# A two-block sequence model on eight cores: row tiles staggered at the start of the last feed-forward stage

## The diff under test

In the last stage, the transposes of row tile 0 are issued within row tile 1's output products (ahead of its 7th of 8 slices). The first two gate blocks are made by row tiles, 48 matmuls of 128 columns for each block and tile: both blocks for row tile 0 right after the output products, then the transposes of row tile 1, then both blocks for row tile 1. ScalarE and VectorE take a row tile to the end before the next one, and split both first gate blocks' weights ahead of it. The gain vectors, the modulation columns and the x2 rows are loaded in the two stages before, where their products are made too. The Fourier part of y is split by itself, between other steps.

```diff
 # TensorE, last stage
+            def project_rows(f, r):
+                rs = slice(r * P, (r + 1) * P)
+                for i in range(2):
+                    for k in range(KD):
+                        mm = three_products(nc, psg[f][:, i, rs], (wg_hi[:, f, i, k, :], wg_lo[:, f, i, k, :]),
+                                            (h_hi[:, k, rs], h_lo[:, k, rs]), k == 0, k == KD - 1)
+                return mm
+            def turn(r):
+                pe.wait_ge(scaled, r + 1)
+                for k in range(KD):
+                    tr = nc.tensor.transpose(psd[r][:, k * P:(k + 1) * P], xn[:, r, k * P:(k + 1) * P], ident[:, :])
+                tr.then_inc(turned, 1)
             for r in range(RT):
                 for k in range(KD):
+                    if r == 1 and k == TURN_AT:      # 6
+                        turn(0)
                     for n in range(D // NB):
 ...
-            for r in range(RT):
-                pe.wait_ge(scaled, r + 1)
...
+            for f in range(SPLIT_ROWS):              # 2
+                pe.wait_ge(g_los, f + 1)
+                pe.wait_ge(h_los, 1)
+                project_rows(f, 0)
+            turn(1)
             def project(f):
+                if f < SPLIT_ROWS:
+                    pe.wait_ge(h_los, RT)
+                    project_rows(f, 1).then_inc(proj, 1)
+                    return
...
 # ScalarE, last stage
             weights_hi(0)
+            weights_hi(1)
             for r in range(RT):
                 act.wait_ge(mixed, r + 1)
                 root(2 * r, psd[r][:, :], x[:, r, :])
-                if r:
-                    shift_half(r - 1)
                 act.wait_ge(x_made, r + 1)
                 root(2 * r + 1, x[:, r, :], xn[:, r, :])
-            round_off(0)
-            shift_half(1)
-            round_off(1)
-            weights_hi(1)
+                shift_half(r)
+                round_off(r)
...
 # SyncE, last stage
+            load_gates(0)
+            load_gates(1)
+            load_down(0)
+            load_down(1)
+            for f in range(NW, FT):
+                sp.wait_ge(g_los, f - NW + 1)
+                load_gates(f)
+                sp.wait_ge(d_los, f - ND + 1)
+                load_down(f)
                 if f == NW:
...
 # VectorE, the stage before (ssd_outputs)
-            for k in range(3, SPLIT):
-                split(k)
+            split(3)
+            split(4)
             take(1)
-            for c in chunks:
-                scale(c)
-            for c in chunks:
-                lows(c)
+            scale(0)
...
+            minus_hi(nc, y_lo[:, :, 0:KF, :], y[:, :, 0:KF, :], y_hi[:, :, 0:KF, :]).then_inc(f_los, 1)
+            scale(1)
+            lows(0)
+            lows(1)
+            split(5)
+            dve.wait_ge(gains_in, 32)
+            nc.vector.tensor_tensor(gm, *(gain_rows(i).rearrange("p (c e) -> p c e", c=2) for i in range(2)), ALU.mult).then_inc(gains, 1)
```

More of the change, by code:

```diff
@@ L2454, in _ @@
             sp.dma_start(own["gain"][:, :], columns(own["g_ssd"], XR), allow_slow_non_contiguous=True).then_inc(own["gain_in"], 16)
+            for i, name in enumerate(("g_pre", "shift", "scale")):
+                sp.dma_start(own["ncol"][:, i, :], columns(own[name], KD), allow_slow_non_contiguous=True).then_inc(own["cols_in"], 16)
         @block.tensor
@@ L2675, in output_weights_lo, with ssd_outputs @@
                                           in1=w_hi[:, k, :].bitcast(F32), op0=ALU.mult, op1=ALU.subtract)
-def ssd_outputs(nc, dec, hf, hb, own, w_hi, w_lo, y_hi, y_lo, ident, ones):
+def ssd_outputs(nc, dec, hf, hb, own, w_hi, w_lo, y_hi, y_lo, ident, ones, gm, xn, x2, row_index, g_mix, gate_mix, gains_in,
+                gains, ab, x_in):
     XR = SW // P
@@ L2694, in ssd_outputs @@
         mix_f, mix_b = m.sem("mix_f"), m.sem("mix_b")
+        f_his, f_los = m.sem("f_his"), m.sem("f_los")
         (eps_set, first_y, made_y, first_skipped, skipped, gated, squared, summed, rooted, inverted, scaled, y_his, y_los,
@@ L2708, in raw, with gain_rows @@
             return third if SLOT[k] == 2 else w[:, SLOT[k], :]
+        def gain_rows(i):
+            return cs[:, 0, KD * i:KD * i + KD, :].rearrange("p k l -> p (k l)")
         def squares(c):
@@ L2726, in _ @@
                 sp.dma_start(raw(k), w_out[k * P:(k + 1) * P, :]).then_inc(w_in[k], 16)
+                if k == 5:
+                    sp.wait_ge(made_y, 1)
+                    sp.dma_start(gain_rows(0), every_partition(g_mix)).then_inc(gains_in, 16)
+                    sp.dma_start(gain_rows(1), every_partition(gate_mix)).then_inc(gains_in, 16)
             for k in range(SPLIT, KD):
@@ L2781, in round_off @@
                 act.wait_ge(scaled, c + 1)
-                nc.scalar.activation(y_hi[:, c, :, :], y[:, c, :, :], ACT.Copy).then_inc(y_his, 1)
+                nc.scalar.activation(y_hi[:, c, KF:, :], y[:, c, KF:, :], ACT.Copy).then_inc(y_his, 1)
             for k in range(SPLIT):
                 split(k)
+            act.wait_ge(own["y_in"], 16 * 2 * OWN_CH)
+            nc.scalar.activation(y_hi[:, :, 0:KF, :], y[:, :, 0:KF, :], ACT.Copy).then_inc(f_his, 1)
             act.wait_ge(eps_set, 1)
@@ L2823, in lows @@
                 dve.wait_ge(y_his, c + 1)
-                minus_hi(nc, y_lo[:, c, :, :], y[:, c, :, :], y_hi[:, c, :, :]).then_inc(y_los, 1)
+                minus_hi(nc, y_lo[:, c, KF:, :], y[:, c, KF:, :], y_hi[:, c, KF:, :]).then_inc(y_los, 1)
             def mix(c, way, done):
@@ L2834, in _ @@
             take(0)
-            for k in range(3, SPLIT):
-                split(k)
+            split(3)
+            split(4)
             take(1)
-            for c in chunks:
-                scale(c)
-            for c in chunks:
-                lows(c)
+            scale(0)
+            ncol = own["ncol"]
+            dve.wait_ge(own["cols_in"], 48)
+            nc.vector.scalar_tensor_tensor(out=ncol[:, 0, :], in0=ncol[:, 2, :], scalar=1.0, in1=ncol[:, 0, :],
+                                           op0=ALU.add, op1=ALU.mult).then_inc(ab, 1)
+            dve.wait_ge(f_his, 1)
+            minus_hi(nc, y_lo[:, :, 0:KF, :], y[:, :, 0:KF, :], y_hi[:, :, 0:KF, :]).then_inc(f_los, 1)
[5 more added lines that the diff above has]
+            nc.vector.tensor_tensor(gm, *(gain_rows(i).rearrange("p (c e) -> p c e", c=2) for i in range(2)), ALU.mult).then_inc(gains, 1)
+        @block.gpsimd
+        def _(pool):
+            for r in range(OWN_CH):
+                pool.indirect_dma_start(xn[:, r, :], None, x2,
+                                        bass.IndirectOffsetOnAxis(ap=row_index[:, r:r + 1], axis=0)).then_inc(x_in[r], 16)
 def own_waves(core):
@@ L2863, in own_order, with output_rows_and_feed_forward @@
     return np.ascontiguousarray(at.reshape(TILES, P).T), np.ascontiguousarray(side, np.float32)
-def output_rows_and_feed_forward(nc, y_hi, y_lo, w_out, w_raw, gain, w_hi, w_lo, g_mix, gate_mix, x2, row_index, g_pre, shift, scale,
-                                 w_gate, w_up,
+def output_rows_and_feed_forward(nc, y_hi, y_lo, w_raw, gain, w_hi, w_lo, gm, xc, xn, x_in, ncol, w_gate, w_up,
                                  w_down, g_post, gate, out, ident, stored):
@@ L2874, in output_rows_and_feed_forward @@
     NW, ND = 2, 2
+    TURN_AT = 6
+    SPLIT_ROWS = 2
     with Mem(nc, "ff") as m:
-        xn = m.sb("xn", P, RT, D)
         h_hi, h_lo = m.sb_r("h_hi", P, KD, OWN), m.sb_r("h_lo", P, KD, OWN)
@@ L2882, in output_rows_and_feed_forward @@
         wd_hi, wd_lo = m.sb_r("wd_hi", P, 2, D), m.sb_r("wd_lo", P, 2, D)
-        sg = m.sb("sg", P, 2, OWN)
-        hidden = m.sb("hidden", P, 2, OWN)
+        sg, hidden = (xc[:, c, 0:4, :].rearrange("p (b k) l -> p b (k l)", b=2) for c in range(2))
         a_hi, a_lo = m.sb_r("a_hi", P, 2, OWN), m.sb_r("a_lo", P, 2, OWN)
@@ L2888, in output_rows_and_feed_forward @@
         gg = w_raw
-        gm, gate_row = wd[:, 1, :], x[:, 1, :]
-        ncol = m.sb("ncol", P, 3, KD)
         stat = m.sb("stat", P, 3 * RT, 4)
@@ L2895, in output_rows_and_feed_forward @@
         psd = [m.ps(f"psd{i}", P, D) for i in range(RT)]
-        w_in = [m.sem(f"w_in{i}") for i in range(2)]
         w_his, w_los, mixed, mix_normed, x_made = (m.sem(n) for n in ("w_his", "w_los", "mixed", "mix_normed", "x_made"))
-        eps_set, cols_in, gains_in, ab, gains = (m.sem(n) for n in ("eps_set", "cols_in", "gains_in", "ab", "gains"))
-        x_in = [m.sem(f"x_in{r}") for r in range(RT)]
+        eps_set, gains_in, gains = (m.sem(n) for n in ("eps_set", "gains_in", "gains"))
         g_in = [m.sem(f"g_in{i}") for i in range(NW)]
@@ L2912, in _, with load_gates, load_down @@
         def _(sp):
[L2913 to L2923, removed]
-                for i, w in enumerate((w_gate, w_up)):
[L2925 to L2930, removed]
-                sp.dma_start(wd[:, f % ND, :], w_down[f * P:(f + 1) * P, :]).then_inc(d_in[f % ND], 16)
-                if f == 0:
```

(64 more changed lines are left out.)

## What the kernel has to compute

```python
def rms_norm(x, g):
    xf = x.astype(jnp.float32)
    y = xf * lax.rsqrt(jnp.mean(xf * xf, axis=-1, keepdims=True) + EPS)
    return (y * g.astype(jnp.float32)).astype(x.dtype)

def modulate(h, shift, scale):
    return h * (1 + scale) + shift

def swiglu(h, w_gate, w_up, w_down):          # 1024 -> 2816 -> 1024
    return (jax.nn.silu(h @ w_gate) * (h @ w_up)) @ w_down
...
        # mixer_output: concatenate([fourier, gated ssd], -1) @ w_out
        x = x + gm_x * rms_norm(mixer_output(uf_x, z_x, xs_x, y_x, d_skip[l], g_ssd[l], w_out[l]), g_post_mix[l])

        hx2 = modulate(rms_norm(x, g_pre_ffn[l]), sf_x, cf_x)
        x = x + gf_x * rms_norm(swiglu(hx2, w_gate[l], w_up[l], w_down[l]), g_post_ffn[l])
```

## The kernel as it stood

| | |
|---|---|
| time, median of 3 runs | 1708.78 us (lowest 1708.17) |
| profiled execution's own time | 1721.53 us |
| its span, slowest core (core 3) | 1719.8 us |
| spans of the 8 cores | 1687.9 to 1719.8 us |
| granted TensorE clock, core 3 | 0.952 |
| TensorE matmuls busy (PE) | 1592.6 us, 93% |
| VectorE (DVE), ScalarE (ACT) busy | 1005.5 us, 58%; 608.3 us, 35% |
| last stage, core 3 | from about 1472.9 us to the end, 247 us |

### Its profile

The page is one execution under the profiler, slowest core; times in us unless marked ns, Lnnn a source line. Parts: engine busy times, 40 slices in busy tenths (PEclk is TensorE's granted clock), DMA queues, the critical chain, the costliest instruction groups (busy, mean ns, idle before and its releaser), DMA issues. The chain is left out here.

```text
span 1719.8 us, 21771 instructions; the slowest of 8 cores (1687.9 to 1719.8 us)
## 1 busy us (share of the span) xinstructions
PE 1592.6 (93%) x8683; PEld 1344.5 (78%) x8683; DVE 1005.5 (58%) x1493; ACT 608.3 (35%) x933; POOL 315.9 (18%) x304
## 2 busy tenths in 40 slices
PE   6999999998999997999997898999999677679996
PEld 6888886676777776888886897888888667579996
DVE  6864622156978406653533656899788467544544
ACT  4642212211111116443432782342323274334442
POOL 3620010100101014111211782211111153000000
PEclk9999999999999998999999998888999899889998
DMA  6435144355554352325332532222232393555552
GB/s 196 134 96 124 44 67 114 91 157 155 176 164 157 108 191 104 111 74 147 94 115 98 171 111 76 63 87 77 74 97 62 111 312 93 123 169 184 184 184 74
DMA packets 97204, 213.66 MB, mean 124 GB/s; under 512 B 27896, under 2 KB 52488, under 8 KB 92096
## 3 DMA queue, kind: packets, MB, share of 16 engines
q1 hardware_dynamic: 82384, 169.70, 32.5%
q0 software_dynamic: 12416, 38.38, 7.7%
q10 hardware_dynamic: 2304, 4.20, 0.7%
HBM read 174.49 MB, written 37.76 MB: 123 GB/s over the span
## 5 line engine op out<-in xcount | busy, mean ns | idle before, releaser
L113 PE MATMUL fc_ps<-fc_x_hi,fc_w_hi 128*128 128x512 f32 (+1 forms) x792 | 310.2, 392 | 7.5 <-DVE fc_w_lo L126 3.8
L113 PE MATMUL fc_ps<-fc_x_lo,fc_w_hi 128*128 128x512 f32 (+1 forms) x792 | 304.3, 384 | 0.0
L113 PE MATMUL fc_ps<-fc_x_hi,fc_w_lo 128*128 128x512 f32 (+1 forms) x792 | 304.3, 384 | 0.0
L2253 DVE SCALAR_TENSOR_TENSOR mc_acc<-mc_ps,mc_taps,mc_acc 128x488 f32<-128x488 f32 (+2 forms) x324 | 216.6, 668 | 28.3 <-ACT mc_acc L2113 14.2
L113 PEld LDWEIGHTS fc_ps<-fc_x_hi,fc_w_hi 128*128 128x128 f32 x792 | 149.7, 189 | 65.8 <-issue 28.9
L113 PE MATMUL mc_ps<-m_h_hi,mc_w_hi 128*128 128x512 f32 (+1 forms) x480 | 180.0, 375 | 4.7 <-DVE mc_w_lo L126 4.7
L113 PE MATMUL mc_ps<-m_h_lo,mc_w_hi 128*128 128x512 f32 (+1 forms) x480 | 179.2, 373 | 0.0
L113 PE MATMUL mc_ps<-m_h_hi,mc_w_lo 128*128 128x512 f32 (+1 forms) x480 | 179.1, 373 | 0.0
L113 PEld LDWEIGHTS fc_ps<-fc_x_hi,fc_w_lo 128*128 128x128 f32 x792 | 149.7, 189 | 29.6
L113 PEld LDWEIGHTS fc_ps<-fc_x_lo,fc_w_hi 128*128 128x128 f32 x792 | 149.8, 189 | 27.8
L113 PEld LDWEIGHTS mc_ps<-m_h_hi,mc_w_hi 128*128 128x128 f32 x480 | 98.5, 205 | 18.7 <-DVE mc_w_lo L126 5.1
(11 more groups left out here) (402 smaller groups left out, 3286.5 us busy)
## 6 DMA issues: line engine op xcount, KB each, us to landing
m_place<-in_w_ada_dram SPq DMA_DIRECT2D x24, 1024.0 KB, 7.1
m_shared<-in_w_mix_dram SPq DMA_DIRECT2D x40, 512.0 KB
ff_wg<-in_w_gate_dram SPq DMA_DIRECT2D x22, 512.0 KB, 4.5
ff_wg<-in_w_up_dram SPq DMA_DIRECT2D x22, 512.0 KB, 5.3
ff_wd<-in_w_down_dram SPq DMA_DIRECT2D x22, 512.0 KB, 3.6
m_x_rows<-in_w_mix_dram SPq DMA_DIRECT2D x20, 512.0 KB, 4.3
s_xbc<-mc_acc POOLq DMA_DIRECT2D x40, 256.0 KB, 2.7
st_ring<-s_xbc SPq DMA_DIRECT2D x16, 640.0 KB, 20.4
```

What stands on the lines that cost most here:

```text
L113: mm = nc.tensor.matmul(to, left[x], right[y], start=(first and p == 0), stop=(last and p == 2))
L2253: last = nc.vector.scalar_tensor_tensor(out=to[:, :, lo:hi], in0=of[:, :, lo + k - half:hi + k - half], scalar=taps[:, t, k:k + 1], in1=to ...
```

## A guess before measuring

TensorE was taken to wait for the norm chains, with block 0's end deciding: 24.8 us against 21.6, about 3 us slower, less 1 to 2 us of clock kept, giving 1710 us, range 1700 to 1723.

## Measured

Run time went up by 1.5%.

The changed kernel took 1736.64 us (median of 4 runs, 1730.78 at the lowest) against 1708.47 us for the kernel before: a ratio of 1.0153, 95% interval 1.0131 to 1.0176, so about 26 us slower. The ratio is of the executions in which no die was held at a lower clock, and so it is less than that of the two medians. The forecast was 1710 us.

What follows compares the result with a forecast made beforehand.

Steps and rivals of the forecast that it cites:

- Halving the columns does not halve a product.: Gate blocks 0 and 1: if weight loading sets 0.11 us per 128-column product, 48 products cost about 5.5 us, not 2.9.
- The sum of the stagger, about 3 us slower.: Last stage, output products' end to block 0's end: 24.8 us with row-tile blocks against 21.6 before, about 3 us slower.
- Less 1 to 2 us of clock kept by shorter idle stretches: TensorE around the first gate blocks: shorter idle stretches keep the clock, taking 1 to 2 us off the loss.
- The strongest way to the other side, 1727 us by narrow products at 0.21 us each: Gate blocks: narrow products stream at a quarter rate, three half blocks cost 31 us, kernel about 1727 us, still within 2%.
- The gain is what the end of block 0 gains, whatever block 1 costs: Last stage: block 0's end starts queued loads; block 3's weights land 16.6 us after it, and TensorE already waits for them.
- The moved loads and VectorE's new order: Estimated 1 us for row tile 0's turning within the output products and 1 us for VectorE work moved to the stage before.

## Review

### Why the prediction was wrong

**The main cause of the measured 26 us** is that the granted TensorE clock fell to half around two blocks of 128-column products and stayed there until wider products came. Two runs show it from both sides. With the change whole and TensorE's idle stretches filled by unused products, both passes ran at full clock on all cores and the kernel took 1711.6 us in place of 1736.6. With the kernel of before and nothing changed but those two blocks, cut into 192 products of 128 columns behind the 13 us norm chain, they ran 41 us at half clock (0.21 us each), and the kernel took 1733.6 us.

On core 5 the sum closes. Against the run with filled idle stretches, the first pass took 18.3 us in place of 10.6, tile 1's transposes 1.9 in place of 1.1, the second pass 20.3 in place of 10.7: 18.2 us by the clock. The first down products, 12 of 512 columns, still ran at 0.43 us in place of 0.23: some 2.4 us more. That is 20.6 of the stage's 23.6 us; the other 3 are the output products (1.5) and what the change costs between them and the first down product at full clock (28.2 us in place of 26.7). Some 2 us more lie ahead of the stage.

Step by step:

- *Halving the columns does not halve a product.* The prediction took 0.11 us for a 128-column product, from transposes, and not 0.06. That was right: 0.111 us at full clock, against 0.120 us for 256 columns. At half clock both widths took 0.213 us, so there a narrower product saved nothing at all. The Trainium skill, "TensorE: Matmul & The Clock Gate", section "LDWEIGHTS (loading the stationary operand)", puts the nanoseconds of a weight load at its columns divided by 1.2, which would be 107 ns for 128. The measured spacing is near it at full clock, 111 ns; at half clock it is 213 ns, and there the measurement decides.
- *The sum of the stagger, about 3 us slower.* Right in size, at full clock. The prediction put the end of block 0 at 22.8 us behind the last output product, beside 2 us ahead of it. In the run with filled idle stretches it is there at 22.7 us (pass 1 begins 1.6 us behind, 10.7 for it, 1.1 for the transposes, 4 for the chain, 5.3 for half of block 0), and that kernel is 0.21% slower than before (0.10 to 0.32%), about 3.6 us. The kernel before has it at 20.5 to 21.7 us; the prediction's 21.6 was read from core 3, the latest of the eight.
- *"Less 1 to 2 us of clock kept by shorter idle stretches": this step failed, and with the wrong sign.* The prediction saw that block 0 of the kernel before ran partly at the lower clock, and concluded that shorter idle stretches would keep the clock. The stretches did get shorter, from 13 us with transposes in it to 1.3 us and about 4 us. But on five of eight cores the clock fell 1.6 to 2.3 us into the first pass, behind the stretch of 1.3 us, and did not come back; on the other three it fell in the stretch of about 4 us. The work behind both was now of the kind that doesn't raise it. In place of a gain of 1 to 2 us, the clock cost 20.6 us on core 5. In the kernel before, 256-column products were back at full clock after about 20 products; runs of 96 and 192 products of 128 columns that began at half clock were not back at their end, after 20 and 41 us. With each product of the two passes made 256 columns wide, and idle stretches left alone, the first pass ran at full clock on all cores and the kernel took 1714.8 us: a doubled load that saves 22 us.
- *The strongest way to the other side, 1727 us by narrow products at 0.21 us each.* The price per product was met for most of them, but not for the reason given: not a slower rate of this type of product, but the clock. At full clock they took 0.11 us. The 1727 us count three half blocks at that price; the fourth, and the first down products at half clock, came on top.
- *"The gain is what the end of block 0 gains, whatever block 1 costs", by the loads behind it.* This step failed too. It was read from one core: TensorE on core 3 of the profile waited 3.9 us for block 3's weights, on the other cores at most 1.2 us. (The wait stayed uneven where the clock was kept: with the row-tile blocks taken out, and with the idle stretches filled, the longest of any core was 3.5 us.) In the changed kernel TensorE was so slow that no core waited, and all that block 1 lost came through: on core 5 its two halves took about 10 us each at half clock.
- *The moved loads and VectorE's new order.* Estimated, with tile 0's turning, at 2 us, they cost about 3: 1.9 us ahead of the stage (from the start of the last twelve mean-square products to the first output product 7.2 us became 9.1) and about 1 us within the output products (1.5 on core 5). They gave little back: with the row-tile blocks taken out and the rest of the change kept the kernel took 1710.7 us, 0.09% over before (-0.05 to 0.23%). What was moved had not been on the path: tile 1's chain starts with the last output product and is as long as it was. Without the row-tile blocks the first gate product, which waits for it, stands 13.2 us behind that on core 0, as in the kernel before.

The Trainium skill, "TensorE: Matmul & The Clock Gate", section "What's actually happening", says that the clock is low by default and that activity releases it. The runs agree for 256- and 512-column products (20 of 256 columns before the full clock on core 5; at most 12 of 512 behind the narrow blocks); a TensorE read as 100% busy with 128-column products at half clock did not release it in 41 us, and there the measurement decides. Why the same 1.3 us idle stretch cost the clock on five cores and spared three is open, and so is whether the filled version could be made to win by a shorter chain: no run asks either.

### What to carry to other kernels

Before a product is narrowed to fill a wait, price it at half clock too: ask whether an idle stretch stands next to it, and whether products of that width ever brought the clock back in this kernel's trace. Where narrow products must follow a wait, fill the wait with unused products, or keep the products wide even if half their columns are thrown away: here both were over 20 us faster than the plain version (1711.6 and 1714.8 us against 1736.6), though neither beat the kernel before. A profile's busy share does not show this, only the granted clock beside it does.

### What the runs showed of the hardware that was not expected

- At half clock, products of this type started 0.213 us apart at 128 columns and at 256; at full clock 0.111 and 0.120. Up to 256 columns width is free in the one and nearly free in the other.
- Products of 128 columns hold the clock but don't restore it: 1.00 throughout some 28 us without a pause, 0.50 throughout 41 us when they began at half clock.
- An idle stretch of 1.3 us ahead of 128-column products was followed, 1.6 to 2.3 us after their start, by the fall to 0.50 on five of eight cores; ahead of 256-column products it was followed by it on none.
